# A stream of expert weights: second matrix in 4 MB transfers from ScalarE's queue, first matrix from SyncE's

### What does this kernel compute?

```python
def clamped_swiglu(h):
    x_glu, x_lin = h[..., ::2], h[..., 1::2]
    x_glu = jnp.minimum(x_glu, SWIGLU_LIMIT)
    x_lin = jnp.clip(x_lin, -SWIGLU_LIMIT, SWIGLU_LIMIT)
    return x_glu * jax.nn.sigmoid(SWIGLU_ALPHA * x_glu) * (x_lin + 1.0)
...
    def expert_block(args):
        xb, e = args
        hb = clamped_swiglu(xb @ w1[e] + b1[e])      # w1[e] 1024 x 2048 f32
        return hb @ w2[e] + b2[e]                     # w2[e] 1024 x 1024 f32
```

### What was edited?

The second matrix of each expert becomes one transfer of 4 MB, eight rows (32 KB) per partition. For all but the first expert and the last three, ScalarE issues it on its own queue after its sigmoid and a wait for the end of the previous expert's hidden product, which is when chunk 7 of that expert is used. SyncE issues the first matrix, and the second one of the first and the last three experts. With eight rows to a partition, the hidden columns are taken in runs of 8 out of 16, so the right operands of the hidden product and of its bias are strided; the last expert keeps its order. The semaphores follow.

```diff
-W1_ROWS, W2_ROWS = 4, 4
-PIECES = {**{c: W1_ROWS for c in range(0, 8, W1_ROWS)}, **{c: W2_ROWS // 2 for c in range(8, 12, W2_ROWS // 2)}}
+W1_ROWS, W2_ROWS = 4, 8
+PIECES = {0: W1_ROWS, 4: W1_ROWS, 8: W2_ROWS // 2}
...
-PAIRED = [CHUNKS * e + k for e in (NE - 3, NE - 2, NE - 1) for k in (0, 4) if (e, k) != (NE - 1, 4)]
+PAIRED = [CHUNKS * e + k for e in (NE - 3, NE - 2) for k in (0, 4, 8)] + [CHUNKS * (NE - 1)]
...
+        def load_w2(eng, e, m, count, slot, done):
+
+            src = expert_w2[0, e, :, :].rearrange("(p k) n -> p k n", k=W2_ROWS)[:, 2 * m:2 * m + 2 * count, :]
+            eng.dma_start(ring[:, slot * SLOT:(slot + count) * SLOT].rearrange("p (k n) -> p k n", k=2 * count), src).then_inc(done, 16)
+
+        def hidden_columns(words, b, h, final):
+
+            if final:
+                return words[:, (2 * b + h) * 512:(2 * b + h + 1) * 512]
+            return words.rearrange("p (q e) -> p q e", e=2 * W2_ROWS)[:, 64 * b:64 * b + 64, W2_ROWS * h:W2_ROWS * h + W2_ROWS]
...
             with sp.Fori(1, TURNS - 2) as it:
                 for n in range(NSLOT + 4, NSLOT + 4 + PER_TURN):
-                    if begins(n):
+                    if begins(n) and n % CHUNKS < 8:
                         refill(it, n)
...
-                            c = 2 * b + h if final else 2 * h + b
-                            mm = pe.matmul(hid[h * 64:(h + 1) * 64, b, :], cols[:, k, :], w[:, c * 512:(c + 1) * 512],
+                            mm = pe.matmul(hid[h * 64:(h + 1) * 64, b, :], cols[:, k, :], hidden_columns(w, b, h, final),
                                            start=False, stop=(k == 7), skip_group_check=True)
...
                     sigmoid(it * GROUP + (j + 1))
+                    act.wait_ge(h_full, it * GROUP + (j + 1))
+                    n = CHUNKS * (j + 1) + 8
+                    act.dma_start(slot_dst(n % NSLOT, 8), chunk_src(it * GROUP + (j + 1), 8)).then_inc(loads_of(n % 48)[0], 16)
                     for dst in takes:
```

More of the change, by code:

```diff
@@ L369, in hybrid_block @@
         unit_loads = [sum(1 + (name[:2] == "au") for n, (name, _) in enumerate(UNITS) if n % 8 == i) for i in range(8)]
-        parts_of_quads = ["early", "third", "third_pair"] + [(n, k) for n in PAIRED for k in (0, 2)]
+        parts_of_quads = ["early", "first_w2", "third", "third_pair"] + [(n, k) for n in PAIRED for k in (0, 2)]
         signals_of = {p: 3 if p == "third" else 1 for p in parts_of_quads}
@@ L409, in chunk_src @@
                 return src.rearrange("o (p k) n -> p (o k) n", k=W1_ROWS)
-            m = part - 8
-            src = expert_w2[0, ds(e, 1), 2 * P * m:2 * P * m + W2_ROWS * P, :]
+            src = expert_w2[0, ds(e, 1), :, :]
             return src.rearrange("o (p k) n -> p (o k) n", k=W2_ROWS)
@@ L573, in _ @@
                 wait_filled(sp, g)
-                first(c)
+                if c == 8:
+                    load_w2(sp, 0, 0, 2, 8, part_ld["first_w2"][0])
+                else:
+                    first(c)
             load_w1(sp, 0, 2, 2, 2, first_ld[1])
-            for c in (10, 12):
-                for s in range(c, c + PIECES[c % CHUNKS]):
+            for slots in ((10, 11), (12, 13, 14, 15)):
+                for s in slots:
                     wait_unit_used(sp, max(n for n in range(len(UNITS)) if s in (UNIT_RAW[n], UNIT_HI[n % 2])))
-                first(c)
+                if slots[0] == 10:
+                    load_w2(sp, 0, 2, 2, 10, loads_of(8)[0])
+                else:
+                    first(12)
             sp.wait_ge(b2_ready, 1)
@@ L599, in refill_in_parts @@
                     wait_used(e, 10 * e, part)
-                    load_w1(sp, n // CHUNKS, n % CHUNKS + k, count, (n + k) % NSLOT, done)
+                    if n % CHUNKS < 8:
+                        load_w1(sp, n // CHUNKS, n % CHUNKS + k, count, (n + k) % NSLOT, done)
+                    else:
+                        load_w2(sp, n // CHUNKS, k, count, (n + k) % NSLOT, done)
             PER_TURN = GROUP * CHUNKS
             for n in range(NSLOT + 4, NSLOT + 4 + PER_TURN):
+                if n % CHUNKS == 8:
+                    continue
                 if n == 2 * CHUNKS:
@@ L616, in _ @@
                     refill_in_parts(n, [(k, 2, part_ld[n, k][0]) for k in (0, 2)])
-                elif begins(n):
+                elif begins(n) and n % CHUNKS < 8:
                     refill(0, n)
@@ L957, in bias_of_hidden @@
                     for h in range(2):
-                        c = 2 * b + h if final else 2 * h + b
-                        pe.matmul(hid[h * 64:(h + 1) * 64, b, :], selB[:, pos, :], b1p[:, c * 512:(c + 1) * 512],
+                        pe.matmul(hid[h * 64:(h + 1) * 64, b, :], selB[:, pos, :], hidden_columns(b1p, b, h, final),
                                   start=True, stop=False, skip_group_check=True)
@@ L1045, in bias_of_y, with second @@
                               start=True, stop=False, skip_group_check=True)
-            def second(odd, c0, nth, turned, last=False):
+            def second(odd, c0, nth, turned, last=False, parts={}):
                 pe.wait_ge(t_free, turned)
@@ L1057, in second @@
                         pe.wait_ge(tail_ld[8 + m], 16)
-                    elif begins(8 + m):
+                    elif begins(8 + m) and nth:
                         pe.wait_ge(loads_of(c0 + 8 + m)[0], nth[8 + m])
+                    if m in parts:
+                        pe.wait_ge(*parts[m])
                     w = ring[:, slot * SLOT:(slot + 1) * SLOT].rearrange("p (k n) -> p k n", k=2)
@@ L1171, in hidden_of_next, with finish_expert @@
                                    last and j == 2)
-            def finish_expert(it, j, before_last=False):
+            def finish_expert(it, j, last=False):
                 use = it * 10 + (3, 6, 8, 10)[j]
@@ L1195, in finish_expert @@
                 turn_hidden(use, e1)
-                bias_of_hidden((j + 1) % 2, e1 + 1, e1 + 1, before_last)
-                second(j % 2, CHUNKS * j, counts(it, j), use + 1)
+                bias_of_hidden((j + 1) % 2, e1 + 1, e1 + 1, last and j == 2)
+                if last and j:
+                    n = CHUNKS * (e1 - 1) + 8
+                    second(j % 2, CHUNKS * j, None, use + 1, parts={m: part_ld[n, m] for m in (0, 2)})
+                else:
+                    parts = {0: part_ld["first_w2"]} if not last and j == 0 else {}
+                    second(j % 2, CHUNKS * j, counts(it, j), use + 1, parts=parts)
             with pe.Fori(0, TURNS - 1) as it:
@@ L1204, in _ @@
             for j in range(GROUP - 1):
-                finish_expert(TURNS - 1, j, j == 2)
+                finish_expert(TURNS - 1, j, True)
                 hidden_of_next(TURNS - 1, j, True)
@@ L1223, in _ @@
                     gather(0, 1, use + 1, i + (2 * TURNS + 2))
-                    nth = [i * 16 + 16 * (TURNS * loads_of(k)[1] + 1 - sum(piece_of(m) == piece_of(k) for m in PAIRED)) for k in range(CHUNKS)]
+                    nth = [i * 16 + 16 * (TURNS * loads_of(k)[1] + 1 - sum(piece_of(m) == piece_of(k) for m in PAIRED + [NCH - 8])) for k in range(CHUNKS)]
                     bias_of_hidden(0, i + (NE + 2), i + (NE + 1))
@@ L1478, in _ @@
             with act.Fori(0, TURNS - 1) as it:
-                n = 3
+                count = 3
                 for j, takes in enumerate(([gT_all, gathered(1, 0), hT_all], [gathered(1, 1), hT_all],
@@ L1482, in _ @@
                     sigmoid(it * GROUP + (j + 1))
+                    act.wait_ge(h_full, it * GROUP + (j + 1))
+                    n = CHUNKS * (j + 1) + 8
+                    act.dma_start(slot_dst(n % NSLOT, 8), chunk_src(it * GROUP + (j + 1), 8)).then_inc(loads_of(n % 48)[0], 16)
                     for dst in takes:
-                        take_turn(dst, it * 10 + n)
-                        n += 1
+                        take_turn(dst, it * 10 + count)
+                        count += 1
             base = 10 * (TURNS - 1)
```

### What did one profiled run look like?

One profiled execution on the slowest core, in us unless ns is written; L12 is line 12 of the kernel. 1 busy time (PEld: TensorE's weight loads), 2 busy tenths in 40 slices (PEclk: granted clock), 3 DMA queues, 4 the chain that ended last, 5 costly groups with the idle time before them and its releaser, 6 DMA issues.

```text
span 1151.1 us, 13913 instructions
## 1 busy us (share of the span) xinstructions
PE 1059.0 (92%) x5766; PEld 502.4 (44%) x5766; DVE 357.2 (31%) x677; ACT 196.1 (17%) x294; POOL 27.8 (2%) x25
## 2 busy tenths in 40 slices
PE   6989899999999999989898999899899989989997
PEld 6768699743333333333333333333333333333332
DVE  6799867541221212121212121212121202111211
ACT  4543734530010001000100010001000100000001
POOL 3200001110000000000000000000000000000000
PEclk9999999999999999999999999999999999999999
DMA  7443477889999999999999999999999999999996
GB/s 241 140 122 110 147 220 266 365 354 416 418 432 432 429 430 433 430 429 432 432 429 430 432 432 430 431 433 432 434 428 432 432 426 435 432 426 426 427 428 274
DMA packets 46635, 435.23 MB, mean 378 GB/s; under 512 B 5098, under 2 KB 23627, under 8 KB 28109
## 3 DMA queue, kind: packets, MB, share of 16 engines
q1 hardware_dynamic: 46358, 434.71, 91.1%
q10 hardware_dynamic: 248, 0.11, 0.1%
HBM read 433.17 MB, written 1.05 MB: 377 GB/s over the span
## 4 chain that ended last, share of the span: by engine, by line
PE 54%; DMA 31%; DVE 7%; ACT 4%; issue 3%; SPq 0%; ACTq 0%; DVEq 0%
DMA ring<-in_expert_w 30%; PE ps L1009 25%; PE ps L1067 12%; PE ps L1089 4%; ACT shared L1462 2%; PE ps L986 1%; PE ps L1030 1%; PE ps L692 1%; PE ps L693 1%; PE ps L694 1%; DVE slot_parts L457 1%; PE ps L887 1%; PE ps L889 1%; PE ps L888 1%; ACT slot_parts L1260 1%
## 5 line engine op out<-in xcount | busy, mean ns | idle before, releaser
L1009 PE MATMUL ps<-ring,shared 128*64 128x512 f32 x2048 | 461.2, 606 | 31.2 <-DMA ring<-in_expert_w 28.4
L1009 PEld LDWEIGHTS ps<-ring,shared 128*64 128x64 f32 x2048 | 149.8, 139 | 335.3 <-issue 285.8
L1067 PE MATMUL ps<-ring,shared 128*64 128x512 f32 x1024 | 227.0, 595 | 4.5 <-ACT shared L1462 1.4
L1915 DVE TENSOR_SCALAR shared<-ps 128x512 f32<-128x512 f32 x31 | 21.4, 692 | 380.8 <-PE ps L1009 380.8
L1472 ACT ACTIVATE shared<-shared 128x512 f32<-128x512 f32 x31 | 19.6, 632 | 699.7 <-DVE shared L1915 699.7
L1067 PEld LDWEIGHTS ps<-ring,shared 128*64 128x64 f32 x1024 | 71.1, 137 | 146.7 <-issue 131.6
L1928 DVE COPY shared<-ps 64x512 f32<-64x512 f32 x31 | 21.2, 683 | 325.3 <-PE ps L1067 325.3
L692 PE MATMUL ps<-u_parts,slot_parts 128*128 128x256 f32 x224 | 65.8, 294 | 6.6 <-DVE slot_parts L457 4.2
L693 PE MATMUL ps<-slot_parts 128*128 128x256 f32 x224 | 64.0, 286 | 0.0
L694 PE MATMUL ps<-u_parts,slot_parts 128*128 128x256 f32 x224 | 64.0, 285 | 0.0
L1462 ACT COPY shared<-ps 128x512 f32<-128x512 f32 x79 | 46.4, 587 | 101.7 <-PE ps L1079 41.5
(11 more groups left out here) (271 smaller groups left out, 787.5 us busy)
## 6 DMA issues: line engine op xcount, KB each, us to landing
ring<-in_expert_w SPq DMA_DIRECT2D x54, 4096.0 KB, 28.2
ring<-in_expert_w SPq DMA_DIRECT2D x78, 2048.0 KB, 29.7
ring<-in_w_in SPq DMA_DIRECT2D x17, 1024.0 KB, 5.7
ring<-in_expert_w SPq DMA_DIRECT2D x12, 1024.0 KB, 20.5
ring<-in_w_out SPq DMA_DIRECT2D x4, 1024.0 KB, 8.8
ring<-in_w_hyena_up SPq DMA_DIRECT2D x2, 1024.0 KB, 6.4
ring<-in_w_attn_up SPq DMA_DIRECT2D x4, 512.0 KB, 11.8
xh<-in_x SPq DMA_DIRECT2D x2, 512.0 KB, 4.6
```

Of the source, the lines that this page charges most:

```text
L1009: mm = pe.matmul(hid[h * 64:(h + 1) * 64, b, :], cols[:, k, :], w[:, c * 512:(c + 1) * 512], start=False, stop=(k == 7), skip_group_check= ...
L1067: mm = pe.matmul(ybk[h * 64:(h + 1) * 64, :], lhs, w[:, kk, wd * 512:(wd + 1) * 512], start=False, stop=(f == 7), skip_group_check=True)
L1915: v.tensor_scalar(glu, hid[:, :, 0::2], LIMIT, None, ALU.min).then_inc(glu_ready, 1)
```

### What were the times without the change?

| | |
|---|---|
| median of 3 runs | 1153.6 us (1152.59 to 1155.12) |
| profiled execution | 1152.93 us, span 1151.1 us |
| TensorE matmul busy | 1059.0 us, 92% of the span |
| DMA queue q1 (SyncE's) | 434.71 MB, packets 91.1% of 16 engines' span |
| DMA queue q10 (ScalarE's) | 0.11 MB, 0.0% |
| chain that ended last | PE 54%, DMA 31%, DVE 7%, ACT 4%, issue 3% |
| idle of TensorE before hidden matmuls (L1009) | 31.2 us, of which DMA of expert weights 28.4 us |

### Did it help?

Slower: a run takes 0.73% more time than it did.

The changed kernel takes 1163.22 us (median of 11 runs, 1157.37 to 1166.89) against 1153.45 us (1152.54 to 1159.42) for the kernel before, measured beside it. The ratio is 1.0073 (95% interval 1.0051 to 1.0094): slower by 0.7%, about 8 us. (The two medians lie 9.8 us, 0.85%, apart, which is within that interval.)

What follows compares the result with a forecast made beforehand. The prediction took the kernel to be bound by the transfers where the change acts. From 1153.6 us it took 4 us for longer runs and added 1.5 us for the late first issue: 1151.1 us, predicted as 1151, range 1143 to 1162.

Steps and rivals of the forecast that it cites:

- That the transfers bound the stretch: Between 450 and 1050 us, DMA share 1.00 at 430 GB/s: 29.3 us of transfers per expert against about 27 us of TensorE.
- The sum: Whole-kernel forecast: 1153.6 us before, minus 4 for longer runs, plus 1.5 for the late first issue, giving 1151.1 us.
- That sharing does no harm: Expert stream: first matrix's second half, delayed behind the second matrix, lands about 21 us after a hidden product, must by 22.
- That the stream never empties: After expert 1's late issue, the transfers keep backlog on both queues, so they never stand still.
- strongest way to the slower side: Shared engines, second matrix early in the ring, slots freed later: transfers stand still 0.4 us per expert, 1164 us; slower: 0.24.
- Longer runs, minus 4 us: Second matrix's runs doubled from 16 KB: rate about 0.45% higher over some 880 us of stream, 4 us saved.
- The late first issue, plus 1.5 us: Expert 1's second matrix asked for at 251.4 us: queue idle 3 us from about 248.5, about 1.5 us coming back.

### Why was the prediction wrong?

The forecast was 1151 us, slightly faster, with 1143 to 1162 us as the range; measured were 1163.22 us. The main cause: on its own queue the second matrix gets its bandwidth ahead of the first matrix that TensorE needs sooner. By the time TensorE has its first matrix the whole second one has landed too, 4.19 MB or 9.8 us of the stream at 430 GB/s (an estimate from the two), so TensorE trails the stream by that much more. Only three experts follow in which it can catch up, so that the kernel ends 19.5 us after the last weights instead of 12.4. With the second matrix put back on SyncE's queue, and all else left, the kernel was level with the one before (ratio 0.9996, 0.9977 to 1.0016). With ScalarE's issue on its own queue as the only change to the kernel before, transfers and runs left as they were, it was slower (1.0042, 1.0019 to 1.0066). With the changed kernel going back to one queue for the last seven experts instead of the last three, the loss was nearly gone (1.0011, 0.9990 to 1.0032).

**That the transfers bound the stretch: right.** The DMA share is 1.00 at 430 GB/s between 450 and 1050 us in both kernels. From this the forecast concluded that only their rate or a standstill could move the end. This is the step that failed. It holds if the weights land in the order in which TensorE uses them. A full DMA share tells that bytes move, not that the next needed ones do. The sum had no term for TensorE's distance behind the stream; it measured 7.1 of the 9.0 us that the profiled execution took longer from the first hidden matmul on.

**That sharing does no harm: wrong.** The forecast counted that the second half of the first matrix lands about 21 us after a hidden product ends and must land by 22. A case in the trace after, where a hidden product ended at 654.3 us: ScalarE's issue, with TensorE's next products on the timeline.

```profile
655.15 0.34 ACTq L1511 DMA_DIRECT2D ring<-in_expert_w  x1
```
```profile
667.40 7.04 PE L1028 MATMUL ps<-ring,shared 128*64 128x512 f32 x32
678.74 9.52 PE L1028 MATMUL ps<-ring,shared 128*64 128x512 f32 x32 [4.29 <-DMA ring<-in_expert_w]
```

The second half starts 24.5 us after that end, not 21; without the wait of 4.29 us it would have been 20.2, not 22. One us of margin in a steady pattern was no margin, since the step from expert to expert varies (25 to 37 us between starts of hidden products in the trace after). What matters more is what else had landed by then. The second half of this first matrix, and the second matrix, each with its issue and its time to landing:

```profile
L608 SPq DMA_DIRECT2D ring<-in_expert_w x1: 333/333/333, 646.4 to 646.4; - x1
DMA to landing us min/median/max: 32.3/32.3/32.3
```
```profile
L1511 ACTq DMA_DIRECT2D ring<-in_expert_w x1: 339/339/339, 655.2 to 655.2; - x1
DMA to landing us min/median/max: 23.7/23.7/23.7
```

They landed together, at 678.7 and 678.9 us. With both on SyncE's queue and all else left, the same two landed one behind the other, at 695.4 and 705.1 us, 9.7 us apart:

```profile
L608 SPq DMA_DIRECT2D ring<-in_expert_w x1: 332/332/332, 664.6 to 664.6; - x1
DMA to landing us min/median/max: 30.8/30.8/30.8
```
```profile
L608 SPq DMA_DIRECT2D ring<-in_expert_w x1: 333/333/333, 673.5 to 673.5; - x1
DMA to landing us min/median/max: 31.6/31.6/31.6
```

The last wait of the changed kernel, for expert 28, is of the same kind (both landed by 1057.7 us). Its second half started 818.5 us after the first hidden matmul, where the kernel before took 807.3: 11.2 us late. From there to the end it took 106.7 us instead of 109.0, so that 2.3 us were made up and 9.0 stayed, but for rounding.

The Trainium skill, "DMA: Bandwidth & Descriptors", section "Queues, rings and completion order", says that each DMA engine takes turns between the queues that have work, a packet at a time. The traces agree in kind: with runs of 32 KB on both queues the second matrix had landed 23.2 us after its issue (median), cut in two transfers with runs of 16 KB against 32 KB after 33.2 to 36.5 us. As 4.19 MB over that time these are 181 and 115 to 126 GB/s of some 430, or 42% and 27 to 29%; even turns by run would be a half and a third. Whether the unit of the turn is the run stays open, as the size of the transfers changed with it, and so do those missing parts.

**That the stream never empties: nearly right.** There are short standstills. The window 850 to 855 us has 334 GB/s; TensorE had waited 3.96 us at 824 us and then taken 10.05 us for 32 hidden matmuls instead of 7.09, so that SyncE's next slot came free late. Two such dips, this and one at 500 us, cost about 1.2 us each. The forecast's strongest way to the slower side gave 1164 us, near the 1163.22 measured. It rightly had the second matrix in the ring early while TensorE waits for the first, but priced this as 0.4 us of standstill of the transfers per expert. That standstill did not come, and of the 9.0 us all but 1.8 fall after the last weights: the nearness is luck.

**Longer runs, minus 4 us: right in kind, too large.** The changed kernel with its second matrix put back on SyncE's queue has the longer runs and takes 29.14 us per expert instead of 29.22, or 2.2 us over 28 experts; each figure is from one trace. The estimate drew on a stage in which some runs were 8 KB as well, and laid the whole difference to the step from 32 to 16 KB. In the changed kernel not even the 2.2 us show: 1057.59 - 472.80 us for 20 experts are 29.24 us each, dips included. In the kernel with one queue they are within the spread of the runs (1151.74 to 1158.17 us).

**The late first issue, plus 1.5 us: about right.** The changed kernel's windows at 252 to 254 us (share 0.48) and 256 to 258 us (0.66) show 1.0 and 0.7 us of standstill where the forecast expected 3. The 1.5 us that it let come back were misread: a share of 0.89 over 5 us leaves 0.55 us. The net of 1.2 us is near 1.5 because the two errors nearly cancel, which is luck. With SyncE issuing it instead, this transfer starts at nearly the same moment (253.7 against 254.5 us); that kernel shows the first standstill too, but is not slower.

**Strided operands.** The forecast gave them no cost, and they have none here: the kernel with both matrices on SyncE's queue has them and is not slower, and 32 matmuls at full clock take 7.09 us in both forms. The 461.2 us that became 465.9 in the changed kernel go with a lower clock behind longer waits: five times 32 hidden matmuls took 9.5 to 10.1 us there after waits of 3.6 to 4.3 us, with a granted clock of 0.50 to 0.53 in their first 5 us; in the kernel before none took over 8.8 us.

### What carries over to other kernels?

Where one queue already fills the transfers and serves a consumer in the order of use, as here, a second queue bought no bandwidth and lost the order: ask of each piece who needs it first, and keep later pieces behind earlier ones. A DMA share of 1.00 in both profiles does not make the kernels equal; look at how long the consumer runs on after the last bytes, and at whether it still waits for data near the end. If such an order must be broken, go back to the order of use early enough for the consumer to catch up: here it gains about 2 us per expert (29.2 us of transfers against 27 us of work), and seven experts were enough where three were not. The Trainium skill, "DMA: Bandwidth & Descriptors", section "Rules for kernel authors", says that spreading transfers over issuing engines brings no bandwidth, as they use the same 16 DMA engines; the 430 GB/s on both sides agree.

### What did the runs show of the hardware?

How a load was cut changed how far its queue pushed ahead of another: beside a queue with runs of 32 KB the same 4 MB took 23 us as one transfer with runs of 32 KB, and 33 to 36.5 us as two transfers with runs of 16 KB. Whether the run or the transfer does it is not shown.

TensorE's granted clock fell after some waits and not after others of like length. After a wait of 4.29 us at 562 us it was 0.58 in the window 560 to 565 us, a mean of parts at 2.4 GHz and at 1.2 GHz, and the 32 matmuls took 9.77 us; after 3.59 us at 1057 us it was 1.00 from 1057 to 1062 us, and they took 7.09 us. In the kernel before, after 2.58 us, they took 8.78 us at 750 us (0.66 from 750 to 755 us) and 7.09 us at 633 us (1.00 from 633 to 638 us). There such a loss was hidden, as the transfers were awaited anyway: the next second half started 29.21 us later in both cases. What it costs where TensorE trails the stream no run here shows by itself.

The part ahead of the experts, of which the change touches only how the first expert's second matrix is loaded, began the hidden products at 234.8 to 239.2 us. A profile pair that differs by 13.2 us thus held 4.2 us that need not be the change's; times from a common event inside the kernel (925.3 against 916.3 us) were the better measure.
